# Convolution input of a decoder trunk: three projection columns for each tile of X instead of two

**Trace summary.** How to read it: one execution, slowest core, us unless ns; L and a number is a source line. 1 busy time by engine, 2 the same in 40 slices (tenths; PEclk the granted TensorE clock), 3 DMA queues, 4 the chain that set the end, 5 groups by cost and what they waited for, 6 DMA issues and landing times.

```text
span 1490.9 us, 22888 instructions; the slowest of 8 cores (1487.6 to 1490.9 us)
## 1 busy us (share of the span) xinstructions
PE 1442.3 (97%) x8114; PEld 748.6 (50%) x8114; DVE 650.7 (44%) x1126; ACT 431.1 (29%) x776; POOL 147.6 (10%) x277
## 2 busy tenths in 40 slices
PE   5899999999999999999999999989999999999996
PEld 1445555555555555555556444455555555555553
DVE  2765656732242124311376477763234223422267
ACT  3522223421101110111244678852110111011143
POOL 1010000102000000000002222220000000000000
PEclk9999999999999999999999999999999999999998
DMA  8459312329222122222205988873222122222125
GB/s 186 123 72 149 48 22 30 57 29 97 33 43 36 28 36 37 36 35 37 29 0 85 135 128 139 132 118 52 40 39 42 31 40 34 42 36 43 29 64 184
DMA packets 62812, 95.95 MB, mean 64 GB/s; under 512 B 15696, under 2 KB 32720, under 8 KB 62672
## 3 DMA queue, kind: packets, MB, share of 16 engines
q0 software_dynamic: 46848, 70.96, 32.5%
q1 hardware_dynamic: 15856, 23.54, 6.6%
HBM read 153.16 MB, written 14.30 MB: 112 GB/s over the span
## 4 chain that ended last, share of the span: by engine, by line
PE 91%; DVE 3%; issue 2%; DMA 2%; ACT 1%; SPq 0%; DVEq 0%; ACTq 0%; POOLq 0%
PE ps L477 43%; PE ps L456 25%; PE ps L439 10%; PE ps L565 7%; DVE H L869 1%; PE ps L627 1%; DMA X<-xT 1%; PE ps L417 1%; PE ps L632 1%; PE ps L592 1%; DMA WR<-wp 1%; PE ps L533 0%; SPq L1131 0%; PE ps L413 0%; ACT REC L834 0%
## 5 line engine op out<-in xcount | busy, mean ns | idle before, releaser
L477 PE MATMUL ps<-H,WR 128*128 128x448 bf16 (+1 forms) x3520 | 648.4, 346 | 0.0
L477 PEld LDWEIGHTS ps<-H,WR 128*128 128x128 bf16 x3520 | 339.8, 97 | 307.2
L456 PE MATMUL ps<-SB,WR 128*128 128x448 bf16 (+1 forms) x2080 | 387.2, 347 | 0.0
L915 DVE TENSOR_TENSOR SB<-SG,ps 128x448 bf16<-128x448 f32 (+1 forms) x220 | 133.7, 608 | 495.8 <-PE ps L477 493.9
L727 ACT ACTIVATE SG<-ps 128x448 f32<-128x448 f32 (+1 forms) x220 | 117.3, 533 | 718.1 <-PE ps L477 718.1
L456 PEld LDWEIGHTS ps<-SB,WR 128*128 128x128 bf16 x2080 | 200.7, 96 | 183.6
L1119 POOL DMA_DIRECT2D WR<-wp x266 | 140.8, 530 | 1229.6 <-PE ps L477 582.4
L900 DVE TENSOR_TENSOR X<-X,ps 128x448 f32<-128x448 f32 (+1 forms) x280 | 169.7, 608 | 161.6 <-PE ps L456 161.2
L439 PE MATMUL ps<-H,WR 128*128 128x448 bf16 (+1 forms) x960 | 192.7, 358 | 8.2 <-DVE H L869 7.6
L439 PEld LDWEIGHTS ps<-H,WR 128*128 128x128 bf16 x960 | 93.5, 98 | 106.2 <-issue 22.3
L697 ACT ACTIVATE SQ<-X 128x448 bf16<-128x448 f32 (+2 forms) x160 | 85.8, 566 | 126.4 <-DVE X L900 79.2
(11 more groups left out here) (84 smaller groups left out, 470.1 us busy)
## 6 DMA issues: line engine op xcount, KB each, us to landing
WR<-wp POOLq DMA_DIRECT2D x234, 256.0 KB, 5.0
WR<-wp POOLq DMA_DIRECT2D x32, 224.0 KB, 4.1
yT<-YST SPq DMA_DIRECT2D x4, 1792.0 KB, 6.3
X<-xT SPq DMA_DIRECT2D x8, 448.0 KB, 10.0
X<-xT SPq DMA_DIRECT2D x4, 896.0 KB, 16.7
Bscr<-REP SPq DMA_DIRECT2D x1, 3072.0 KB, 35.6
X<-xT SPq DMA_DIRECT2D x8, 225.0 KB, 7.8
yT<-YST SPq DMA_DIRECT2D x4, 320.0 KB, 5.1
```

The costliest lines, as they stand in the source:

```text
L456: mm = e.matmul(ps[:, b, 0:n], lhsT=w[:, k, :], rhs=src[:, k, c0:c1], start=k == 0, stop=k == npl - 1)
L477: mm = e.matmul(ps[:, b, 0:n], lhsT=w[:, k, :], rhs=H[:, k, c0:c1], start=k == 0, stop=k == NCH - 1)
L915: e.tensor_tensor(out=SB[:, jj, c0:c1], in0=SG[:, SG_NO[l, j, ti] % 3, 0:n], in1=ps[:, bank["up", l, j, ti], 0:n], op=ALU.mult).then_inc(* ...
```

**Starting point.**

| | us |
|---|---|
| median of 3 runs (1492.13 to 1495.08) | 1493.43 |
| the profiled execution | 1492.46 |
| its span, slowest core | 1490.9 |
| TensorE busy | 1442.3 (97%) |
| VectorE busy | 650.7 (44%) |
| ScalarE busy | 431.1 (29%) |

**Task.**

```python
def rms_norm(x, g):
    xf = x.astype(jnp.float32)
    y = xf * lax.rsqrt(jnp.mean(xf * xf, axis=-1, keepdims=True) + EPS)
    return (y * g.astype(jnp.float32)).astype(x.dtype)

def conv_mixer(h, prev, w_conv_in, conv_w, w_conv_out):
    T = h.shape[1]
    b, c, xi = jnp.split(h @ w_conv_in, 3, axis=-1)
    u = c * xi
    up = jnp.concatenate([prev.astype(u.dtype), u], axis=1)
    v = conv_w[0] * up[:, 0:T] + conv_w[1] * up[:, 1:T + 1] + conv_w[2] * up[:, 2:T + 2]
    y = (b * v) @ w_conv_out
    return y, up[:, -CONV_STATE:]
```

**Modification.** The convolution input works columns 0, 1 and 2 of a tile while X comes in, column 2 of tiles 0 and 1 behind columns 0 and 1 of tile 1. UB and US get a third buffer each, the weights a ninth slot WX for piece 8. The copy of the old state moves from tile 0 to tile 1 of each column; the bias rows move from behind unit (2, 1) to behind unit (3, 1). X tile 1 is issued behind weight two and not three, and the weights from piece six behind the second part of X tile 2, not behind the first part of X tile 3.

```diff
--- before.py
+++ after.py
@@ -129,29 +129,22 @@
 
 CONV = [("square", 0, 0, 8), ("sum", 0), ("root", 0), ("scale", 0, 0, 8),
         ("unit", 0, 0, None), ("square", 1, 0, 4), ("taps", 0, 0), ("square", 1, 4, 8),
-        ("unit", 1, 0, 1), ("root", 1), ("scale", 1, 0, 8), ("taps", 1, 0), ("square", 2, 0, 8)]
-for _t in range(1, NTL):
-    _next = _t + 1 if _t < NTL - 1 else None
-    CONV.append(("unit", 0, _t, _next))
-    if _next:
-        CONV += [("root", _next), ("scale", _next, 0, 4)]
-    CONV.append(("taps", 0, _t))
-    if _t < NTL - 2:
-        CONV.append(("square", _t + 2, 0, 4))
-    CONV.append(("unit", 1, _t, None))
-    if _next:
-        CONV.append(("scale", _next, 4, 8))
-    CONV.append(("taps", 1, _t))
-    if _t < NTL - 2:
-        CONV.append(("square", _t + 2, 4, 8))
-    if _t == 1:
-        CONV.append(("consts",))
-    if _t == 2:
-        CONV.append(("prep",))
-for _m in range(2, NCH):
+        ("unit", 1, 0, 1), ("root", 1), ("scale", 1, 0, 8), ("taps", 1, 0),
+        ("unit", 0, 1, None), ("taps", 0, 1), ("square", 2, 0, 4),
+        ("unit", 1, 1, None), ("taps", 1, 1), ("square", 2, 4, 8), ("consts",),
+        ("unit", 2, 0, 2), ("root", 2), ("scale", 2, 0, 4), ("taps", 2, 0),
+        ("unit", 2, 1, None), ("scale", 2, 4, 8), ("taps", 2, 1), ("square", 3, 0, 4),
+        ("unit", 0, 2, None), ("taps", 0, 2), ("square", 3, 4, 8),
+        ("unit", 1, 2, 3), ("root", 3), ("scale", 3, 0, 4), ("taps", 1, 2), ("square", 4, 0, 4),
+        ("unit", 2, 2, None), ("scale", 3, 4, 8), ("taps", 2, 2), ("square", 4, 4, 8), ("prep",),
+        ("unit", 0, 3, 4), ("root", 4), ("scale", 4, 0, 4), ("taps", 0, 3),
+        ("unit", 1, 3, None), ("scale", 4, 4, 6), ("taps", 1, 3),
+        ("unit", 2, 3, None), ("scale", 4, 6, 8), ("taps", 2, 3),
+        ("unit", 0, 4, None), ("taps", 0, 4), ("unit", 1, 4, None), ("taps", 1, 4), ("unit", 2, 4, None), ("taps", 2, 4)]
+for _m in range(3, NCH):
     for _t in range(NTL):
         CONV += [("unit", _m, _t, None), ("taps", _m, _t)]
-        if (_m, _t) == (2, 1):
+        if (_m, _t) == (3, 1):
             CONV.append(("rows",))
 CONV_UNITS = [(step[1], step[2]) for step in CONV if step[0] == "unit"]
 
@@ -180,6 +173,16 @@
 STORED = list(dict.fromkeys((p[0], p[2]) if p[0] in ("q", "o") else p for p in PIECES))
 STORED_NO = {p: n for n, p in enumerate(STORED)}
 N_CONV_IN = PIECE_NO[("cout", 0)]
+
+
+def slot_of(n):
+
+    return n if n <= NW else (n - 1) % NW
+
+
+def slot_held_by(n):
+
+    return None if n <= NW else n - NW - 1 if n <= 2 * NW else n - NW
 
 
 def hidden_order(gi):
@@ -298,10 +301,11 @@
     H = mk("H", [NCH, NT], BF16, "H", 0)
     SB = mk("SB", [NCH, NT], BF16, "S", 0)
     WR = mk("WR", [NW, 8, 128], BF16, "W", 0)
-    UB = mk("UB", [2, 2180], BF16, "T", 0)
-    US = mk("US", [2, 16, 6], BF16, "T", 8736)
-    CSB = mk("CSB", [2, 450], F32, "T", 9120)
-    VT = mk("VT", [2, 450], F32, "T", 12736)
+    UB = [mk("UB0", [2180], BF16, "T", 0), mk("UB1", [2180], BF16, "T", 4384), mk("UB2", [2180], BF16, "B", 0)]
+    US = [mk("US0", [16, 6], BF16, "T", 8768), mk("US1", [16, 6], BF16, "T", 8960), mk("US2", [16, 6], BF16, "B", 4384)]
+    WX = mk("WX", [8, 128], BF16, "B", 4576)
+    CSB = mk("CSB", [2, 450], F32, "T", 9152)
+    VT = mk("VT", [2, 450], F32, "T", 12768)
     KP = mk("KP", [2, NT], BF16, "T", 0)
     PB = mk("PB", [2, 2, 2, 512], BF16, "T", 8992)
     OWN = mk("OWN", [16, 16, 4], F32, "T", 8992)
@@ -372,10 +376,10 @@
         c0, c1 = T_in[ti]
         z0, zt1 = max(c0, 2), min(c1, C_S0)
         vt = CONV_UNITS.index((m, ti)) % 2
-        parts = [(VT[:, vt, 0:zt1 - z0], [UB[:, m % 2, z0 - 2 + j:zt1 - 2 + j] for j in range(3)])]
+        parts = [(VT[:, vt, 0:zt1 - z0], [UB[m % 3][:, z0 - 2 + j:zt1 - 2 + j] for j in range(3)])]
         if c1 > C_S0:
             parts.append((VT[:, vt, zt1 - z0:zt1 - z0 + 64].rearrange("p (b t) -> p b t", t=4),
-                          [US[:, m % 2, :, j:j + 4] for j in range(3)]))
+                          [US[m % 3][:, :, j:j + 4] for j in range(3)]))
         return parts
 
 
@@ -397,8 +401,8 @@
 
         def weight(*piece):
             n = PIECE_NO[piece]
-            pe.wait_ge(*at("w%d" % (n % NW), n))
-            return WR[:, n % NW]
+            pe.wait_ge(*at("w%d" % slot_of(n), n))
+            return WR[:, slot_of(n)] if n != NW else WX
 
         def norm_sums(ni, ti):
             c0, c1 = NORM_TILES[ni][ti]
@@ -984,20 +988,20 @@
                 m, ti, _ = a
                 c0, c1 = T_in[ti]
                 no = CONV_UNITS.index((m, ti))
-                if ti == 0:
+                if ti == 0 and m >= 3:
+                    dve.wait_ge(*at("gated", m - 3, NTL - 1))
+                if ti == 1:
                     dve.wait_ge(*at("state_in"))
-                    if m >= 2:
-                        dve.wait_ge(*at("gated", m - 2, NTL - 1))
-                    e.tensor_copy(out=US[:, m % 2, :, 0:2], in_=SCB[:, m, :, :]).then_inc(*done("us_old", m))
+                    e.tensor_copy(out=US[m % 3][:, :, 0:2], in_=SCB[:, m, :, :]).then_inc(*done("us_old", m))
                 b = bank["cin", m, ti][1]
                 t1 = min(c1, C_S0)
                 dve.wait_ge(*at("c_copy", m, ti))
                 dve.wait_ge(*at("cin_ps", m, ti, 1))
-                tt = e.tensor_tensor(out=UB[:, m % 2, c0:t1], in0=CSB[:, no % 2, 0:t1 - c0], in1=ps[:, b, 0:t1 - c0],
+                tt = e.tensor_tensor(out=UB[m % 3][:, c0:t1], in0=CSB[:, no % 2, 0:t1 - c0], in1=ps[:, b, 0:t1 - c0],
                                      op=ALU.mult)
                 if c1 > C_S0:
                     o0 = C_S0 - c0
-                    e.tensor_tensor(out=US[:, m % 2, :, 2:6],
+                    e.tensor_tensor(out=US[m % 3][:, :, 2:6],
                                     in0=CSB[:, no % 2, o0:o0 + 64].rearrange("p (b t) -> p b t", t=4),
                                     in1=ps[:, b, o0:o0 + 64].rearrange("p (b t) -> p b t", t=4), op=ALU.mult)
                     tt = e.tensor_tensor(out=U32[:, m, :], in0=CSB[:, no % 2, o0 - 2:o0 + 64],
@@ -1110,13 +1114,15 @@
             if n == 6:
                 e.dma_start(out=SCB[:, :, :, :], in_=scT.rearrange("p (k b t) -> p k b t", k=8, b=16)).then_inc(*landed("state_in"))
             if n == 6:
-                pool.wait_ge(*at("x3_0"))
+                pool.wait_ge(*at("x2_1"))
+            if n == NW + 1:
                 e.dma_start(out=OHB[:, :], in_=onehot[:, :]).then_inc(*landed("onehot_in"))
-            if n >= NW:
-                pool.wait_ge(*at(*piece_used(n - NW)))
+            if n > NW:
+                pool.wait_ge(*at(*piece_used(slot_held_by(n))))
             npl = len(FF_GROUPS[piece[2]]) if piece[0] == "down" else 8
             stored = STORED_NO[(piece[0], piece[2]) if piece[0] in ("q", "o") else piece]
-            e.dma_start(out=WR[:, n % NW, 0:npl, :], in_=wp[stored, :, 0:npl * 128].rearrange("p (k n) -> p k n", n=128)).then_inc(*landed("w%d" % (n % NW), n))
+            slot = WR[:, slot_of(n), 0:npl, :] if n != NW else WX[:, 0:npl, :]
+            e.dma_start(out=slot, in_=wp[stored, :, 0:npl * 128].rearrange("p (k n) -> p k n", n=128)).then_inc(*landed("w%d" % slot_of(n), n))
 
 
     def sync_program(e):
@@ -1126,7 +1132,7 @@
         for ti, (c0, c1) in enumerate(T_in):
             per = NCH // X_PARTS[ti]
             if ti == 1:
-                sp.wait_ge(*at("w3", 3))
+                sp.wait_ge(*at("w2", 2))
             for h in range(X_PARTS[ti]):
                 e.dma_start(out=X[:, per * h:per * (h + 1), c0:c1], in_=xv[:, per * h:per * (h + 1), c0:c1]
                             ).then_inc(*landed("x%d_%d" % (ti, h)))
```

**Forecast.** The prediction took TensorE, 97% busy over the span, to bound the kernel. From 1493.4 us it took 2.0 us for tile 4 and 1.2 us for the earlier X tile 1, giving 1490.2 us, range 1486.8 to 1493.6.

**Effect.** The kernel needs nearly the same time, 0.30% more.

The changed kernel is slower: 1497.73 us (median of 10 runs) against 1492.06 us, ratio 1.0030 with a 95% interval of 1.0021 to 1.0039, so about 4.5 us (3.1 to 5.8).

A forecast was written before the change was run, and what follows sets the result against it.

The forecast's parts named there:

- the losses of tiles 2 and 3: TensorE's waits in each tile's first unit for the second half of its scaling: 1.96 us each, forecast to stay.
- late weights six to eight: Weights issued near 36 us into X's transfers, needed from 50 us: TensorE stalls 3 to 6 us, about 1495.5 us; slower 0.08.
- Tile 4's loss of 2.0 us: TensorE's wait for tile 4's scaling goes: last scale ends about 11.4 us after the sums, needed at 11.8 us.
- X tile 1 behind weight two: At the start, the tile should come 1 to 2 us sooner; TensorE waits for it, so 1.2 us counted as won.
- a chain of latencies and not a full VectorE: Reason for 1.96 us lost per tile: ScalarE passes, four scales, taps and product precede the second four scales.

**Why the prediction was wrong.**

It forecast 3.2 us less, 1490.2 us, and the kernel took about 4.5 us more, 1497.73 us, outside the range of 1486.8 to 1493.6 us.

- **The main cause: a wait that the prediction did not look at.** It said that the losses of tiles 2 and 3 stay at 2 us each, since one unit still lies between the norm's sums and the first use. That step failed for tile 2. It followed units, roots, scales and taps through the new list and left out the small step among them in which ScalarE copies the attention sinks. The change moved that step ahead of unit (2, 0), and the sinks, 0.1 KB issued behind all of X, land at about 58 us. On the slowest core ScalarE waited 5.1 us; the scales of tile 2 came 2.85 us later; TensorE idled for 3.0 us in one piece, ran on at a granted clock of 0.50 for some 5 us and lost 1.9 us more by that. Tile 2 lost 6.7 us where 2.0 were expected (5.4 to 7.4 us over the eight cores). Moving that step back behind tile 2 took the ratio to the kernel before from 1.0030 to 0.9993; issuing the sinks earlier with the order unchanged took it to 0.9997; and the wait alone, put into the kernel with two columns, made that 1.0050.
- **It was to be seen in the profile before.** There the same copy began on the landing of the sinks, and on six of the eight cores ScalarE waited for it, 0.7 to 2.6 us. A step with no slack at all had been moved some 3 us earlier, and the sinks landed 1.5 us later than before. The rival that the prediction named, late weights six to eight, did not come: weights six to eight were issued at 36 to 39 us as forecast, but from 36 to 112 us no core's TensorE waits for a weight in the changed kernel's profile. That this rival's number, 1495.5 us, lies near the measured time is chance.
- **Tile 4's loss of 2.0 us was to go, and stayed at 1.9 us.** (The 1.96 us came of a pace of 0.187 us for a matmul; at the 0.189 us of 56 matmuls in a row it is 1.9 us.) The step that failed: with two units between sums and first use the last scale is in time. The scale's own time was forecast nearly right (11.4 us behind the sums' end, measured about 12), and would have cost 0.4 us. But the unit also takes the PSUM bank in which the norm stands, and waited for it ahead of its first matmul, not its ninth. With the waits for a unit's banks set part by part the loss was 0.4 us, and the kernel, the sinks issued early as well, reached 0.9982 (0.9971 to 0.9993) of the kernel before, 2.7 us less.
- **X tile 1 behind weight two was to be worth 1.2 us, and no run shows that gain.** SyncE's wait was some 1.5 us shorter, yet the first squares of the tile began at a median of 27.8 us against 27.4 us before. With weight three put back alone the ratio was 1.0034 (1.0022 to 1.0046) against 1.0030 (1.0021 to 1.0039), too close to tell 0 from 1.2 us. The traces of all seven kernels that were run, one execution of each, leave room for some 0.7 us: over the eight cores the root of tile 1 begins at a median of 34.3 to 34.9 us in the three with weight three, at 33.3 to 34.5 us in the four with weight two. That the weights still in flight took the time back was not tested.
- **Right:** with one unit between the sums and the first use, the losses of tiles 2 and 3 stay. Tile 3's stayed at 1.9 us, and with the sinks out of the way tile 2's is 2.0 us, so the third column fills none of that idle time. The reason given, a chain of latencies and not a full VectorE, is right only over the whole: in the chain itself VectorE hardly rests (busy for 8.85 of the 10 us from 80 to 90 us in the changed kernel, core 0), since taps, gate and product stand in its list between the two halves of the scaling. An order of these steps without that was not tested.

**What to carry to other kernels.**

When steps are put in a new order, go through every step of each engine's list that waits for something from outside, however small, and compare when the engine will come to it with when that thing lands; a wait of zero in the old profile may be one without slack. A transfer that is needed early belongs ahead of the bulk on its queue, not behind it. And before a unit's slack is counted by its data, count its buffers: with banks that go round, the wait may be for the bank that an earlier step still holds, and it is best placed ahead of the first instruction that writes it.

**What the runs showed of the hardware.**

A transfer of 0.1 KB took 15.9 to 18.6 us to land on the eight cores of the changed kernel, where it was issued behind five tiles of X, its issue alone keeping SyncE's queue for 6.5 us on core 0; issued ahead of X tile 2 it still took 9.9 to 11.1 us. Four waits of TensorE of 0.2 to 0.6 us, spread over four matmuls, left the granted clock at 1.00 (60 to 70 us with the early sinks), while with one of 3.0 us the clock was 0.50 for some 5 us on the slowest core, and 1.00 again from 72 us. On core 7 of the changed kernel with X tile 1 behind weight three, one of 2.1 us, with two of 0.2 us behind it, was followed by 0.50 from 65 to 67 us.
